# A depthwise convolution on TensorE: tiles of 32 channels by 4 samples become tiles of 16 channels by 8 samples with two output phases

### What does this kernel compute?

```python
def conformer_conv(u, b_glu, w_dw, b_dw, ln_g, ln_b):
    # u (B,S,2*CONV_W) pointwise projection output -> (B,S,CONV_W)
    u = u + b_glu
    a = u[..., :CONV_W] * jax.nn.sigmoid(u[..., CONV_W:])
    c = lax.conv_general_dilated(a, w_dw, window_strides=(1,), padding=[(CONV_K - 1, 0)],
                                 dimension_numbers=('NWC', 'WIO', 'NWC'),
                                 feature_group_count=CONV_W) + b_dw
    return jax.nn.silu(layernorm(c, ln_g, ln_b))
...
        c = conformer_conv(u_conv, b_glu[l], w_dw[l], b_dw[l], ln_g[l], ln_b[l])
        y_conv = (c * jax.nn.silu(g_conv)) @ w_pw[l] + b_pw[l]
...
        merged = gates[:, :, 0] * y_attn + gates[:, :, 1] * y_conv + gates[:, :, 2] * y_cross
        x = x + merged @ w_out[l]
    return rmsnorm(x, final_norm_g)
```

### Which lines change?

The sums are formed in a new tiling. A tile holds 16 channels at 8 time shifts, and a matmul has 32 output columns, which are 16 channels at two phases (even and odd samples); it runs over 256 columns instead of 512. A convolution chunk has 32 matmuls as before (two halves by four steps by four tiles). VectorE writes `aT` with even and odd samples apart. The copies into `Rt` go through a DRAM buffer, `taps`: four DMAs to DRAM and, after SyncE has waited for them, two DMAs back, with rows of 268 bf16 elements. The sums leave PSUM in a copy by VectorE (`cst`), and two DMAs on GpSimd's queue lay them out again with one channel a row (`cfp`), from which ScalarE takes squares and bf16 copy. The column sums of the LayerNorm come later in TensorE's order, after one to three of the gate projections. The weight matrices are built from a tap table of their own, and two memsets of GpSimd are gone.

```diff
@@ -134,6 +135,8 @@
     wout_d = din("wout", [128, KC, 1024])
     wmem_d = din("wmem", [128, KC, 1024])
     out_d = nc.dram_tensor("out", [NTOK, D_MODEL], F32, kind="ExternalOutput").ap()
+
+    taps_d = nc.dram_tensor("taps", [2 * NTG, 2, 2, 8, 16, 4, TG // 2 + 12], BF, kind="Internal").ap()
 
     A = Arena(nc, ARENA)
     psum = nc.alloc_psum_tensor("psum", [128, 4096], F32)
...
@@ -199,11 +202,15 @@
 
 
     XS = 75264
-    CP = 32
-    RW = 544
-    Rt = view(0, [4, 4, RW], BF)
+    CPV = 16
+    NV = CPV + NTOK // 2
+    TU = TG // 2
+    RWV = 272
+    RV = TU + 12
+    Rt = view(0, [4, 8, RWV], BF)
     ytmp = [view(17408 + s * 2048, [TG], F32) for s in range(2)]
     stmp = [view(21504 + s * 1024, [TG], BF) for s in range(2)]
+    cst = [view(71168 + s * 2048, [TG], F32) for s in range(2)]
     cfp = view(23552, [4, TG], F32)
     cbf = view(31744, [4, TG], BF)
     csq = view(35840, [4, TG], BF)
...
@@ -213,7 +220,7 @@
     w_ul = view(XS, [4, KC, 128], BF)
     w_ug = view(XS + SLAB, [4, KC, 128], BF)
     w_gc = view(XS + 2 * SLAB, [4, KC, 128], BF)
-    aT = view(XS + 3 * SLAB, [4, CP + NTOK], BF)
+    aT = [view(XS + 3 * SLAB + cp * 8 * NV, [2, 2, NV], BF) for cp in range(2)]
     wmem_sb = A.view(gC_off, [KC, 1024], BF)
     sig = [A.view(gC_off + 12288 + s * 2048, [TG], F32) for s in range(2)]
     Lw = A.view(gX_off, [128, 32], BF)
...
@@ -280,6 +288,10 @@
 
     def v3(a):
         return a.rearrange("p (a b) -> p a b", a=4)
+
+
+    def by_parity(a):
+        return a.rearrange("p (v q) -> p q v", q=2)
 
 
     def H_AT(bi, kc):
...
@@ -509,13 +521,15 @@
                 if tg == 0 and c == 0:
                     e.wait_ge(S("Lw"), 8)
                 if c % 2 == 0:
-                    e.wait_ge(S("R%d" % (c // 2)), 16 * 16 * (tg + 1))
-                banks.open(e, ("c", tg, c), cb, "cfp", 4 * tg + c + 1)
-                for jj in range(8):
-                    for m in range(4):
-                        ins = e.matmul(bank(cb)[m * 32:(m + 1) * 32, :], lhsT=Lw[:, (4 * c + m) * 8 + jj, :],
-                                       rhs=Rt[:, c, m, 4 * jj:4 * jj + TG], start=jj == 0, stop=jj == 7,
-                                       tile_position=(0, 32 * m))
+                    e.wait_ge(S("R%d" % (c // 2)), 32 * (tg + 1))
+                banks.open(e, ("c", tg, c), cb, "cst", 4 * tg + c + 1)
+                for h in range(2):
+                    for j in range(4):
+                        for mq in range(4):
+                            m = 4 * h + mq
+                            ins = e.matmul(bank(cb, h * TU, (h + 1) * TU)[mq * 32:(mq + 1) * 32, :],
+                                           lhsT=Lw[:, (8 * c + m) * 4 + j, :], rhs=Rt[:, c, m, 4 * j:4 * j + TU],
+                                           start=j == 0, stop=j == 3, tile_position=(0, 32 * mq))
                 ins.then_inc(S("bank%d" % cb), 1)
 
             def ln_stats(tg):
...
@@ -691,14 +705,15 @@
                         glu(n // 4, n % 4)
                     elif n > 16:
                         qc_unit(0, n - 17, side4())
-                ln_stats(tg)
-                if nx == NTG:
-                    cross_scores(0)
                 for c in range(4):
                     if nx < NTG:
                         gc_unit(nx, c)
                     else:
                         gx_unit(0, c, side4())
+                    if c == (0, 0, 2, 1)[tg]:
+                        ln_stats(tg)
+                        if nx == NTG:
+                            cross_scores(0)
 
             for H in range(16):
                 tg, hd = H // 4, H % 4
...
@@ -817,13 +832,13 @@
                 gate(("gc", tg, c), sgc[tg % 2][:, c, :], "sgc")
 
             def conv_out(tg, c):
-                e.wait_ge(*banks.full(("c", tg, c)))
+                e.wait_ge(S("cr%d" % (c % 2)), 32 * (2 * tg + c // 2 + 1))
                 if tg == 0 and c == 0:
                     e.wait_ge(S("gA"), 16)
                 elif c == 0:
                     e.wait_ge(*banks.full(("ms", tg - 1)))
-                act(csq[:, c, :], bank(c % 2), AF.Square, bias=consts[:, C_BDW + c:C_BDW + c + 1])
-                act(cbf[:, c, :], bank(c % 2), AF.Identity, bias=consts[:, C_BDW + c:C_BDW + c + 1]).then_inc(S("cbf"), 1)
+                act(csq[:, c, :], cfp[:, c, :], AF.Square, bias=consts[:, C_BDW + c:C_BDW + c + 1])
+                act(cbf[:, c, :], cfp[:, c, :], AF.Identity, bias=consts[:, C_BDW + c:C_BDW + c + 1]).then_inc(S("cbf"), 1)
 
             def ln_factor(tg):
                 e.wait_ge(*banks.full(("mu", tg)))
...
@@ -840,7 +855,7 @@
                 e.wait_ge(S("lnmul"), n + 1)
                 if n >= 2:
                     e.wait_ge(S("gC"), n - 1)
-                act(stmp[c % 2], ytmp[c % 2], AF.Silu, bias=consts[:, C_LNB + c:C_LNB + c + 1],
+                act(by_parity(stmp[c % 2]), ytmp[c % 2].rearrange("p (q v) -> p q v", q=2), AF.Silu, bias=consts[:, C_LNB + c:C_LNB + c + 1],
                     scale=consts[:, C_LNG + c:C_LNG + c + 1]).then_inc(S("swish"), 1)
 
             def gx_gate(tg, hd):
...
@@ -952,10 +967,10 @@
             for tg in range(NTG):
                 nx = tg + 1
                 for c in range(4):
-                    conv_out(tg, c)
                     n = 4 * tg + c + 5
                     if n < 16:
                         tanh(n // 4, n % 4)
+                    conv_out(tg, c)
                 table(AF.Ln)
                 ln_factor(tg)
                 if nx == NTG:
...
@@ -1147,12 +1162,16 @@
                 ts(s_, s_, 1.0, ALU.add, 0.5, ALU.mult).then_inc(S("sig01"), 1)
                 e.wait_ge(S("sig01"), 4 + n + 1)
                 e.wait_ge(*banks.full(("ul", tg, c)))
-                stt(aT[:, c, CP + tg * TG:CP + (tg + 1) * TG], bank(banks.place["ul", tg, c][0]), col(C_BGLU + c), s_,
-                    ALU.add, ALU.mult).then_inc(S("aT"), 1)
+                stt(aT[c // 2][:, :, c % 2, CPV + tg * TU:CPV + (tg + 1) * TU], by_parity(bank(banks.place["ul", tg, c][0])),
+                    col(C_BGLU + c), by_parity(s_), ALU.add, ALU.mult).then_inc(S("aT"), 1)
 
             def conv_out(tg, c):
-                e.wait_ge(S("cbf"), 4 * tg + c + 1)
-                ts(cfp[:, c, :], bank(c % 2), col(C_BDW + c), ALU.add).then_inc(S("cfp"), 1)
+                n = 4 * tg + c
+                if n == 0:
+                    e.wait_ge(S("gA"), 16)
+                if n >= 2:
+                    e.wait_ge(S("cr%d" % (n % 2)), 32 * (n // 2))
+                take(("c", tg, c), cst[c % 2], bank(c % 2), "cst")
 
             def ln_var(tg):
                 e.wait_ge(S("m2"), tg + 1)
...
@@ -1166,7 +1185,7 @@
                 y = ytmp[c % 2]
                 if n >= 2:
                     e.wait_ge(S("swish"), n - 1)
-                tt(y, cfp[:, c, :], bank(2), ALU.subtract).then_inc(S("lnsub"), 1)
+                stt(y, cfp[:, c, :], col(C_BDW + c), bank(2), ALU.add, ALU.subtract).then_inc(S("lnsub"), 1)
                 e.wait_ge(S("lnsub"), n + 1)
                 e.wait_ge(S("rsl"), tg + 1)
                 tt(y, y, rsl, ALU.mult).then_inc(S("lnmul"), 1)
...
@@ -1467,19 +1485,27 @@
             load("w_ul", w_ul, win_d[2])
             load("w_gc", w_gc, win_d[4])
 
-            e.wait_ge(S("E32"), 3)
-            e.wait_ge(S("consts"), 16)
+            e.wait_ge(S("memT"), 32)
             e.wait_ge(S("memn"), KC)
             for p in range(8):
-                tt(Lw[:, 16 * p:16 * p + 16, :], E32.unsqueeze(1).to_broadcast([128, 16, 32]),
-                   consts[:, C_WR + 16 * p:C_WR + 16 * p + 16].unsqueeze(2).to_broadcast([128, 16, 32]),
+                tt(Lw[:, 16 * p:16 * p + 16, :].rearrange("p t (k q) -> p t k q", q=2),
+                   E16.unsqueeze(1).unsqueeze(3).to_broadcast([128, 16, 16, 2]),
+                   wdw[:, 32 * p:32 * p + 32].rearrange("p (t q) -> p t q", q=2).unsqueeze(2).to_broadcast([128, 16, 16, 2]),
                    ALU.mult).then_inc(S("Lw"), 1)
-            e.wait_ge(*banks.full(("o", 15)))
-            e.memset(aT[:, :, 0:CP - CH], 0.0).then_inc(S("aT0"), 1)
-            e.memset(Rt[:, :, :, RW - 8:RW], 0.0).then_inc(S("Rt0"), 1)
             e.wait_ge(S("gA"), 16)
             load("w_qc", w_qc, win_d[5])
             load("w_gx", w_gx, win_d[6])
+
+            for tg in range(NTG):
+                for c in range(4):
+                    n = 4 * tg + c
+                    e.wait_ge(S("cst"), n + 1)
+                    if tg > 0:
+                        e.wait_ge(S("lnsub"), n - 3)
+                    for h in range(2):
+                        e.dma_start(out=cfp[64 * h:64 * h + 64, c, :].rearrange("p (q v) -> p q v", q=2),
+                                    in_=cst[c % 2][:, h * TU:(h + 1) * TU]
+                                    ).then_inc(S("cr%d" % (c % 2)), 16)
 
             e.wait_ge(*banks.full(("ms", 3)))
             e.wait_ge(S("gC"), 16)
...
@@ -1513,19 +1539,22 @@
```

(55 more changed lines are left out.)

### What does the profiler show before the change?

The page is one execution under the profiler, slowest core; times in us unless marked ns, Lnnn a source line. Parts: engine busy times, 40 slices in busy tenths (PEclk is TensorE's granted clock), DMA queues, the critical chain, the costliest instruction groups (busy, mean ns, idle before and its releaser), DMA issues.

```text
span 669.6 us, 11229 instructions; the slowest of 8 cores (664.2 to 669.6 us)
## 1 busy us (share of the span) xinstructions
PE 636.1 (95%) x3639; PEld 288.0 (43%) x3705; DVE 320.4 (48%) x490; ACT 310.4 (46%) x519; POOL 91.2 (14%) x120
## 2 busy tenths in 40 slices
PE   7769999999999999999999999999999999999995
PEld 5323444344444444443444444444444444444442
DVE  6657656636136354553444333344343344444445
ACT  4547878574336465577677222222222212222224
POOL 5130000040000000020001211122212222122110
PEclk9889999999999999999999999999999999999999
DMA  8969604603842324119980920210021000411013
GB/s 226 326 190 113 198 1 67 123 2 54 177 102 62 95 50 102 52 23 161 171 149 4 150 37 1 94 64 33 27 88 75 32 33 32 157 64 64 32 64 157
DMA packets 25831, 61.17 MB, mean 91 GB/s; under 512 B 3376, under 2 KB 15792, under 8 KB 23856
## 3 DMA queue, kind: packets, MB, share of 16 engines
q0 software_dynamic: 7904, 25.17, 20.5%
q1 hardware_dynamic: 17728, 35.03, 17.6%
q10 hardware_dynamic: 144, 0.26, 0.1%
HBM read 62.09 MB, written 8.39 MB: 105 GB/s over the span
## 4 chain that ended last, share of the span: by engine, by line
PE 83%; ACT 5%; DVE 4%; issue 4%; DMA 2%; SPq 1%; DVEq 0%; ACTq 0%
PE psum L326 50%; PE psum L577 12%; PE psum L599 8%; ACT arena L734 5%; PE psum L516 4%; DVE arena L1021 2%; DMA arena<-win 2%; DVE arena L1029 2%; PE psum L381 1%; PE psum L547 1%; PE psum L556 1%; PE psum L455 1%; PE psum L436 1%; PE psum L472 1%; PE psum L560 1%
## 5 line engine op out<-in xcount | busy, mean ns | idle before, releaser
L326 PE MATMUL psum<-arena 128*128 128x512 bf16 x1625 | 381.8, 382 | 7.9 <-DVE arena L1249 2.9
L326 PEld LDWEIGHTS psum<-arena 128*128 128x128 bf16 x1664 | 160.5, 98 | 209.6 <-issue 24.0
L734 ACT ACTIVATE arena<-psum 128x512 bf16<-128x512 f32 (+1 forms) x260 | 145.9, 592 | 188.8 <-PE psum L326 174.1
L1021 DVE TENSOR_TENSOR arena<-psum,arena 128x512 f32<-128x512 f32 (+2 forms) x143 | 106.4, 746 | 151.4 <-PE psum L577 57.3
L734 ACT ACTIVATE arena<-arena 128x512 f32<-128x512 f32 (+4 forms) x157 | 101.8, 656 | 113.6 <-DVE arena L1021 97.1
L1021 DVE TENSOR_TENSOR arena<-arena 128x512 f32<-128x512 f32 (+3 forms) x99 | 63.2, 645 | 75.5 <-ACT arena L734 65.5
L577 PE MATMUL psum<-arena 128*128 128x512 bf16 x370 | 96.7, 379 | 0.7
L1400 POOL TENSOR_TENSOR arena<-arena 128x512 f32<-128x512 f32 (+4 forms) x57 | 59.7, 1052 | 161.3 <-DVE arena L1029 157.4
L1029 DVE SCALAR_TENSOR_TENSOR arena<-psum,arena 128x512 f32<-128x512 f32 (+2 forms) x52 | 37.0, 712 | 51.8 <-PE psum L577 42.6
L734 ACT ACTIVATE arena<-psum,arena 128x512 bf16<-128x512 f32 (+4 forms) x58 | 35.5, 646 | 51.9 <-PE psum L516 33.6
L599 PE MATMUL psum<-arena 128*128 128x512 bf16 x251 | 57.0, 379 | 0.3
(11 more groups left out here) (70 smaller groups left out, 221.3 us busy)
## 6 DMA issues: line engine op xcount, KB each, us to landing
arena<-win POOLq DMA_DIRECT2D x11, 1024.0 KB, 16.0
arena<-xtok SPq DMA_DIRECT2D x16, 512.0 KB, 4.2
arena<-xm SPq DMA_DIRECT2D x15, 512.0 KB, 12.8
arena<-arena SPq DMA_DIRECT2D x96, 67.5 KB, 2.1
out<-arena POOLq DMA_DIRECT2D x12, 512.0 KB, 3.0
arena<-win SPq DMA_DIRECT2D x8, 512.0 KB, 16.4
arena<-wo POOLq DMA_DIRECT2D x3, 1024.0 KB, 29.0
arena<-arena SPq DMA_DIRECT2D x32, 67.4 KB, 2.1
```

Source lines behind the costliest of these rows:

```text
L326: ins = e.matmul(bank(b), lhsT=w[:, c, kc, :], rhs=src[:, kc, :], start=kc == 0, stop=kc == KC - 1)
L734: return e.activation(out=out, in_=in_, func=func, **kw)
L1021: return e.tensor_tensor(out=out, in0=in0, in1=in1, op=op)
```

### What were the times without the change?

| what | value |
|---|---|
| time, median of 3 runs | 668.08 us (668.06 to 672.7) |
| the profiled execution's own time | 671.18 us |
| its span, slowest core | 669.6 us |
| spans of the 8 cores | 664.2 to 669.6 us |
| mean granted TensorE clock of the cores | 0.993 to 0.998 of full speed |
| TensorE matmuls busy | 636.1 us, 95% of the span |
| VectorE, ScalarE, GpSimd busy | 320.4, 310.4, 91.2 us |
| convolution stage, first to last convolution matmul | 179.9 to 280.6 us |

### Faster or slower?

Change in run time: +7.5%.

The kernel became slower: 722.5 us (median of four, 719.09 to 731.11) against 669.13, a ratio of 1.0751 with an interval of 1.0712 to 1.0791. The ratio is of the three executions that count as fast (719.09 to 724.26 us); the profiled one, 731.11 us, counts as slow, and on two of its eight cores, 0 and 1, the transfers of taps took longer than on the other six. The views of the kernel after are of core 0 where nothing else is said.

The account below looks back on a forecast made before the run. The prediction took TensorE to bound the kernel where the change acts. 14 us saved less about 10 given back (3 to 4 at the first taps, some 6 before the LayerNorm's statistics) made 664 us, range 651 to 678.

Parts of the forecast that it names:

- 14 us saved on TensorE: Convolution matmuls with half the columns: 16 chunks each fall from 1.84 to about 0.95 us, 14 us in all.
- 10 given back: DMA added in two places, before the convolution and before the LayerNorm's statistics, costs about 10 us of the saving.
- the wait for the first taps: Before the first convolution chunks: first copies just fit, the second pair waits behind them, costing 3 to 4 us.
- first relayout of some 15 us: Taps of two chunks through DRAM: 5 us each way plus 2 us landing each, starting at 165.04 us, just fitting.
- two later relayouts in a group: Later tap transfers through DRAM: two in some 26 us nearly fill the DMA engines but should hold; no cost charged.
- 41 ns of an engine on a row of 536 bytes: Tap transfers through DRAM: estimated packet price, for 2,048 packets out and 2,048 back per relayout of two chunks.
- the strongest way to the other side: Tap packets cost 60 ns, relayouts over 20 us; TensorE waits every group, about 678 us; 0.22 for over 1% slower.
- the relay, put at 1.5 us a group: Between sums and LayerNorm statistics: 6 to 8 us, about 5 covered; 1.5 us or more a group, some 6 in all.

### Why was the prediction wrong?

**What it said.** 664 us, 651 to 678: 14 us saved on TensorE, and 10 given back, 3 to 4 us in a wait for the first taps and 6 us at the LayerNorm's sums. Measured: 722.5 us, a ratio of 1.075 to the kernel before.

**Main cause: the two DMA paths that the change adds.** One is the way of the taps, the shifted copies of the convolution's input, which are written into a DRAM scratch and read back; the other is the relay, which lays the sums out again between PSUM and the LayerNorm. With no writes into the scratch and no relay the kernel took 670.1 us, a ratio of 0.998 to the kernel before; with both it took 722.5. Together they cost 52 us. They do not add up, because they run side by side and each by itself is long enough to hold a group of 512 tokens, for which TensorE needs 27 us: 32 us with the taps alone, 40 us with the relay (and the reads of taps) alone.

| kernel | us | ratio to before |
|---|---|---|
| the changed kernel | 722.5 | 1.075 |
| relay of the sums left out | 710.6 | 1.063 |
| taps written for the first group alone | 727.4 | 1.086 |
| both of these | 690.7 | 1.029 |
| no writes at all, no relay | 670.1 | 0.998 |

Read from the bottom: the writes of the first group cost 21 us. On top of these the writes of the later groups cost 20 us by themselves, the relay 37, and both together 32. That the relay covers for the writes, and the writes for the relay, is why leaving out one of them gained 12 us or lost 5.

**The first step that failed: the wait for the first taps, put at 3 to 4 us.** It came to 21. The prediction let a first relayout of some 15 us start at 165 us and just fit, as if the engines were free. The first writes went out while GpSimd's load of the cross-attention weights held the engines: from 160 to 168 us that queue took 99.9% of the 16 engines, and 56 of the 2,112 packets of the first batch started. So 16 to 22 us went by on the eight cores before the reads could be issued, where a later batch with an idle queue before it took 8 to 12. That the weights are the reason is my reading; their load was not moved.

**The second: two later relayouts in a group, put at nothing.** The prediction put 41 ns of an engine on a row of 536 bytes, both ways, an estimate without its working, below the 60 ns that it had read for packets of 0.9 KB, which in the kernel before were nearly all copies from SBUF to SBUF; no row that it read was a write of short rows into DRAM. The reads came out at 46 to 47 ns. The writes took 46 to 64 ns behind reads on six cores of the changed kernel, 99 and 110 on the two slowest, and 60 to 71 on the slowest core of the kernel without the relay. SyncE, which waits for one batch before it issues the next, so began a relayout every 15 to 18 us on those six cores (about 20 on the other two), where two have to fit into TensorE's 27. The prediction named this as the strongest way to the other side, with 60 ns a packet and over 20 us a relayout (19 by its own terms), and priced it at 678 us. It had the mechanism and nearly the packet's price, and undersized what follows: with the relay left out, the kernel took 710.6 us.

**Rows that start anywhere are a part of that price.** With rows of the same 536 bytes that start on multiples of 256, the writes took 40 to 43 ns a packet behind reads, and the kernel 713.3 us; with packed rows of 512 bytes, which leave out the 12 samples of look-back, it took 700.6 us, and a write landed after 6.5 us instead of 12.1 (medians of one core each). The Trainium skill, DMA: Bandwidth & Descriptors, section How a descriptor splits into AXI transactions, says of reads that a transaction has to start on a 256-byte boundary, and gives 25 beats for an unaligned descriptor of 576 bytes against 18. The writes here went that way, 46 to 64 ns against 40 to 43; the reads, for which the Trainium skill words its rule, did not get cheaper (47 and 46 ns), and the 99 ns are not explained by it.

**The third, and the largest: the relay, put at 1.5 us a group.** The prediction treated it as a latency of 6 to 8 us once a group, of which the new order covers about 5. There are four relays a group, and ScalarE takes each in its queue before the next sigmoid, on which VectorE's GLU and then its next copy out of PSUM stand. A slow relay so delays the next one too. On six of the eight cores TensorE waited 20 to 26 us in front of the column sums for this chain, and for taps hardly at all after the first group.

**And the two paths share the engines, which the prediction left out.** The relays are slow because the taps move at the same time: beside the reads of taps two relays of a group took 7.5 and 7.9 us, without any transfer of taps 2.7 (median). With the reads of the later groups taken away, and the relay and its order kept, the kernel went from 727.4 to 702.5 us, and TensorE's waits in front of the column sums from 26.8 to 8.7: 25 of the relay's 37 us were such collisions. The reads by themselves did not hold TensorE: with the relay left out as well as the later writes it did not wait for taps after the first group, though they were read in every one. The other 12 us I put down to the relay's own length and its place in the queues; taking the sums one chunk later on ScalarE gave 9 us, in a kernel that kept the reads. The Trainium skill, DMA: Bandwidth & Descriptors, section Issuing engines are not separate DMA queues, says that DMAs started by different engines run on the same 16 DMA engines and interleave; the trace agrees, GpSimd's relays of 128 KB taking 7.9 us beside SyncE's reads.

**The saving was real, and was not kept.** A chunk of 32 matmuls fell from 1.84 to 1.02 us, against 0.95 foreseen; 16 x 0.82 = 13 us. In the changed kernel TensorE's busy time in the stage still hardly fell, 129.95 us against 131.78 on the slowest core of each profiled execution: idle in front of the taps, it ran at a granted clock of 0.79 to 0.85 instead of 1.00, and a chunk behind such a wait took 1.90 us. Worked out, the lower clock took back 129.95 - (131.78 - 13) = 11 us. Without the two DMA paths the gain reached the end of some cores only. On one at full clock three groups gained 11.8 us and the last lost 4.5, its chunks waiting for ScalarE and VectorE, which were still at the LayerNorm of the group before; it ended 8.7 us earlier than before. Another, whose first chunk waited 3.5 us for its taps and whose next matmuls ran at a clock of 0.76, ended where it had, and the slowest core decides. That the new order, with the LayerNorm's sums behind gate projections, makes the last group longer is my reading; it was not undone by itself.

**What stays open.** Why writes cost 99 and 110 ns a packet on two cores and 46 to 64 on the other six of the same execution, and 31 to 51 in batches without reads: order behind reads and traffic of the other cores were not separated. Nor is it shown why the kernel got 5 us slower when the later writes alone were left out.

### What carries over to other kernels?

Price a new DMA path from a row with the same direction, memory and row length; the one taken here from SBUF copies was too low for writes of short, unaligned rows into DRAM. Count all transfers of a stage, old and new, as users of the same engines, the loads that are under way when the first one starts above all, and place small latency-bound ones, like a relay between two engines, where no bulk transfer starts. When two added paths run side by side, take out both: taking out either alone can show no effect. And read more than the slowest core: here it waited for taps where six of eight waited for the relay.

### What was not expected of the hardware?

- Writes of 536-byte rows from SBUF to DRAM, behind reads of the same rows, took 46 to 64 ns of a DMA engine on six cores and 99 and 110 on two, the reads 47 ns; with rows starting on multiples of 256 bytes the writes took 40 to 43 ns, the reads 46.
- While GpSimd's queue held 99.9% of the 16 engines for 8 us with a load of weights, 56 packets of SyncE's queue started.
- The issue of one write DMA of 512 rows of taps on SyncE took 0.37 to 7.1 us (median 1.4), where the small copies before took 0.6.
- The changed stage idles TensorE enough that most of what fewer columns save is taken back by the clock: 13 us saved, 11 us returned, as worked out on the slowest core.
